# Two of the four gate units of each layer by seven block products, in two pieces between the attention's steps

**Profile.** How to read it: one execution, slowest core, us unless ns; L and a number is a source line. 1 busy time by engine, 2 the same in 40 slices (tenths; PEclk the granted TensorE clock), 3 DMA queues, 4 the chain that set the end, 5 groups by cost and what they waited for, 6 DMA issues and landing times.

```text
span 3089.5 us, 80656 instructions
## 1 busy us (share of the span) xinstructions
PE 3053.5 (99%) x36584; PEld 2625.7 (85%) x36584; DVE 1440.8 (47%) x2838; ACT 486.1 (16%) x1192; POOL 53.8 (2%) x87
## 2 busy tenths in 40 slices
PE   9999999999999999999998999999999999999998
PEld 7886894978699999999998967898995976999894
DVE  4454556544401110111014565767555565677655
ACT  1240110042111111111111101211110101121110
POOL 0000000000000000000000000000000000000000
PEclk9999999999999999999999999999999999999999
DMA  6524443432799999999996444435344444434442
GB/s 248 184 94 163 167 172 146 179 137 102 289 424 418 426 426 427 426 427 426 426 426 264 163 157 181 162 137 182 146 164 174 166 157 168 175 137 164 164 163 89
DMA packets 63101, 714.21 MB, mean 231 GB/s; under 512 B 7568, under 2 KB 9232, under 8 KB 11888
## 3 DMA queue, kind: packets, MB, share of 16 engines
q1 hardware_dynamic: 59040, 700.48, 57.6%
q0 software_dynamic: 1152, 8.02, 0.7%
q10 hardware_dynamic: 2768, 3.70, 0.5%
HBM read 709.29 MB, written 1.05 MB: 230 GB/s over the span
## 4 chain that ended last, share of the span: by engine, by line
PE 95%; DVE 3%; POOL 1%; ACT 1%; issue 0%; DMA 0%; POOLq 0%; SPq 0%; DVEq 0%; ACTq 0%
PE psum L702 29%; PE psum L816 20%; PE psum L913 16%; PE psum L836 10%; PE psum L923 8%; PE psum L1531 2%; PE psum L1218 1%; PE psum L943 1%; PE psum L979 1%; POOL statistics L620 1%; PE psum L881 1%; PE psum L1379 1%; PE psum L740 1%; PE psum L736 1%; PE psum L1050 1%; PE psum L888 0%
## 5 line engine op out<-in xcount | busy, mean ns | idle before, releaser
L702 PE MATMUL psum<-arena,weight_ring 128*128 128x128 f32 (+1 forms) x5312 | 720.2, 297 | 0.0
L702 PEld LDWEIGHTS psum<-arena,weight_ring 128*128 128x128 f32 x5312 | 680.6, 192 | 32.1 <-issue 4.1
L913 PE MATMUL psum<-arena,weight_ring 128*64 128x80 f32 x14336 | 530.4, 233 | 0.3 <-issue 0.3
L913 PEld LDWEIGHTS psum<-arena,weight_ring 128*64 128x64 f32 x14336 | 510.3, 137 | 6.7 <-issue 6.5
L2054 DVE TENSOR_TENSOR arena<-arena,psum 128x80 f32<-128x80 f32 x224 | 53.4, 238 | 689.8 <-ACT arena L1597 689.8
L923 PE MATMUL psum<-arena,weight_ring 128*64 128x80 f32 x7168 | 281.7, 233 | 1.4 <-issue 1.4
L816 PE MATMUL psum<-weight_ring,arena 128*128 128x128 f32 x2400 | 276.2, 275 | 0.0
L816 PEld LDWEIGHTS psum<-weight_ring,arena 128*128 128x128 f32 x2400 | 272.0, 192 | 0.0
L923 PEld LDWEIGHTS psum<-arena,weight_ring 128*64 128x64 f32 x7168 | 263.1, 137 | 1.7 <-issue 1.7
L702 PE MATMUL psum<-weight_ring,arena 128*128 128x256 f32 (+4 forms) x892 | 200.3, 384 | 0.0
L702 PEld LDWEIGHTS psum<-weight_ring,arena 128*128 128x128 f32 x892 | 160.7, 190 | 36.8 <-issue 15.0
(11 more groups left out here) (356 smaller groups left out, 2967.5 us busy)
## 6 DMA issues: line engine op xcount, KB each, us to landing
weight_ring<-in_experts SPq DMA_DIRECT2D x224, 1536.0 KB, 13.1
weight_ring<-in_ffn_up SPq DMA_DIRECT2D x44, 2048.0 KB, 7.7
weight_ring<-in_second_wide SPq DMA_DIRECT2D x42, 2048.0 KB, 7.8
weight_ring<-in_first_wide SPq DMA_DIRECT2D x34, 2048.0 KB, 8.3
weight_ring<-in_ffn_down SPq DMA_DIRECT2D x20, 2048.0 KB, 7.7
weight_ring<-in_dense_up SPq DMA_DIRECT2D x11, 2048.0 KB, 7.7
weight_ring<-in_dense_down SPq DMA_DIRECT2D x5, 2048.0 KB, 7.5
weight_ring<-in_ffn_down SPq DMA_DIRECT2D x4, 1024.0 KB, 5.2
```

What stands on the lines that cost most here:

```text
L702: m = pe.matmul(o, lhs, rhs, start=i == 0, stop=i == len(terms) - 1)
L913: mm = pe.matmul(psum[g * STRIP:(g + 1) * STRIP, q % 4, m * CAP:(m + 1) * CAP], w[:, m, k, g * STRIP:(g + 1) * STRIP], chosen[:, k, :], st ...
```

**Timings so far.**

| | before |
|---|---|
| median of 3 runs | 3091.69 us (3091.17 to 3092.77) |
| profiled execution, its own time | 3091.24 us |
| its span | 3089.5 us |
| PE busy | 3053.5 us (99%) |
| DVE busy | 1440.8 us (47%) |
| ACT busy | 486.1 us (16%) |
| chain that ended last | PE 95%, DVE 3%, POOL 1%, ACT 1% |
| layer 0's attention, 139 to 150 us | PE 11.00, DVE 6.59, ACT 5.50 us of 11 |
| the same, 150 to 180 us | PE 30.00, DVE 17.72, ACT 16.21 us of 30 |
| the same, 180 to 200 us | PE 20.00, DVE 8.45, ACT 7.61 us of 20 |

**Task.**

```python
def _mixer(h, pos, rel_table, w_in, b_gate, lq1, lk1, lq2, lk2, lam_init, diff_subln_g,
           mla_q_norm_g, w_uq, mla_kv_norm_g, w_ukv, w_branch_diff, w_branch_mla, w_out):
    B, S, _ = h.shape
    z = h @ w_in
    dq, dk, dv, cq, ckv, kr, gl = jnp.split(z, IN_SPLIT_IDX, axis=-1)
...
    o_a = _diff_attention(dq.reshape(B, S, DIFF_HEADS, 2, DIFF_HEAD_DIM),
...
    o_b = _mla(cq, ckv, kr, pos, mla_q_norm_g, w_uq, mla_kv_norm_g, w_ukv)
    g = jax.nn.sigmoid(gl + b_gate)
    g_a, g_b = g[..., :D_MODEL], g[..., D_MODEL:]
    m = g_a * (o_a @ w_branch_diff) + g_b * (o_b @ w_branch_mla)
```

**Modification.** The second and the fourth gate unit of each layer (gate4 to 7 and gate12 to 15) are computed as seven products of half-sized blocks (the tokens, the inner dimension and the tiles of a unit are each cut in two, so that a matmul has 128 columns where it had 256), in two pieces: `gates1` and `gates3` with four of the seven products, `gates1_end` and `gates3_end` with three. `GATES1` now places them so that steps 4, 9 and 11 have no gate product. VectorE makes four sums of weight blocks and seven joins for each such unit; ScalarE copies one of the products. The joins come in `gate_work(i)`, which is called at the end of VectorE's iteration i, behind the scores of map i and the weights of map i-1. The token sums that the dk, dv and dq products use stay in place until `gates3_end` has been multiplied, and the loading of `ln_mix` waits for that.

```diff
-GATES1 = spread(1, 1, 1, 1, 1, 1, 1, 1, 1, 2, 2, 2, 1, 0, 0)
+GATE_SEVENS = order("gates1", "gates3")
+GATES1 = [("gate0",), ("gate1", "gate2"), ("gate3",), ("gates1",), (), ("gates1_end",), ("gate8",), ("gate9", "gate10"), ("gate11",), (), ("gates3",), (), ("gates3_end",), (), ()]
+GATE_COPIES = order(*[name for names in GATES1 for name in names if name[-4:] != "_end"])
+GATE_UNIT = {name: int(name[5:]) if name[:5] == "gates" else int(name[4:]) // 4 for name in GATE_COPIES}
...
-    *attention_order(MAPS1, GATES1, "gate"),
+    *attention_order(MAPS1, GATES1, ""),
...
-    **{f"gate{n}": ("gate", n + 1) for n in range(2 * KT)}, o_turn0=("oT", 1), o_turn1=("oT", 2),
+    **{name: ("qkv_copied", 7 + n) for n, name in ((n, name) for name, n in GATE_COPIES.items() if name not in GATE_SEVENS)},
+    **{part: ("gate", 7 * n + count) for name, n in GATE_SEVENS.items() for part, count in ((name, 3), (f"{name}_end", 7))}, o_turn0=("oT", 1), o_turn1=("oT", 2),
...
-        qkv_tokens = [view(kb, KT * SEQ, "p (j k t) -> p j k t", j=4, k=KT // 2) for kb in (85, 64)]
+        layer_tokens = view(89, KT * SEQ, "p (j k t) -> p j k t", j=4, k=KT // 2)
+        gate_first = view(84, SEQ)
...
+        def gate_weights(j):
+
+            return extra[2 + j // 2][:, j % 2 * GEMM // 4:(j % 2 + 1) * GEMM // 4].rearrange("p (k m c) -> p k m c", k=KT // 2, m=2)
...
-                    pool.wait_ge(*f["full"].by(0, JOBS1[0]["dv1_end"] + 1))
-                else:
-                    pool.wait_ge(*f["x"].by(0))
+                pool.wait_ge(*f["full"].by(l, JOBS1[l]["gates3_end"] + 1))
...
+                def gate_products(name, w):
+
+                    def of_weights(i, kk):
+                        return lambda m, k: w[:, kk * KT // 2 + k, (2 * m + i) * P:(2 * m + i + 1) * P]
+
+                    def of_sums(j):
+                        return lambda m, k: gate_weights(j)[:, k, m, :]
+
+                    def of_tokens(kk, h):
+                        return lambda k: xT[:, kk * KT // 2 + k, h * P:(h + 1) * P]
+
+                    def of_token_sums(j):
+                        return lambda k: layer_tokens[:, j, k, :]
+
+                    if name in GATE_SEVENS:
+                        pe.wait_ge(*landed(c, 0))
+                        terms = ((of_weights(0, 0), of_tokens(0, 0)), (of_weights(0, 1), of_tokens(1, 0)),
+                                 (of_sums(1), of_token_sums(1)), (of_sums(2), of_token_sums(2)))
+                    else:
+                        terms = ((of_sums(0), of_token_sums(0)), (of_sums(3), of_tokens(1, 1)), (of_weights(1, 1), of_token_sums(3)))
+                    for j, (weight, token) in enumerate(terms):
+                        if name in GATE_SEVENS and j == 2:
+                            pe.wait_ge(*gates_summed(l, 4 * GATE_SEVENS[name] + 4))
+                        for m in range(2):
+                            at = j * SEQ + m * P
+                            mm = product([(pair(J, name)[:, at:at + P], weight(m, k), token(k)) for k in range(KT // 2)])
+                    mm.then_inc(f["full"].sem, 1)
...
                 for i in range(MAPS1 + 3):
-                    for n in GATES1[i]:
-                        pe.wait_ge(*banks_free(f"gate{n}", l))
-                        if n % 4 == 0:
-                            pe.wait_ge(*landed(c, 0))
-                        at = n % 4 * P
+                    for name in GATES1[i]:
+                        pe.wait_ge(*banks_free(name, l))
                         w = slot(c, KT, 512)
-                        product([(pair(J, f"gate{n}")[:, 0:SEQ], w[:, k, at:at + P], xT[:, k, :]) for k in range(KT)]).then_inc(f["full"].sem, 1)
-                        if n % 4 == 3:
+                        if name[:5] == "gates":
+                            gate_products(name, w)
+                            last = name[-4:] == "_end"
+                        else:
+                            n = int(name[4:])
+                            if n % 4 == 0:
+                                pe.wait_ge(*landed(c, 0))
+                            at = n % 4 * P
+                            product([(pair(J, name)[:, 0:SEQ], w[:, k, at:at + P], xT[:, k, :]) for k in range(KT)]).then_inc(f["full"].sem, 1)
+                            last = n % 4 == 3
+                        if last:
...
+                def copy_gates(names):
+
+                    for name in names:
+                        if name[-4:] == "_end":
+                            continue
+                        act.wait_ge(*f["full"].by(l, J[name] + 1))
+                        if name in GATE_SEVENS:
+                            if GATE_SEVENS[name] > 0:
+                                act.wait_ge(*f["gate"].by(l, 7 * GATE_SEVENS[name] - 5))
+                            place = gate_first
+                        else:
+                            n = int(name[4:])
+                            place = gate1[n // KT][:, n % KT, :]
+                        nc.scalar.copy(place, pair(J, name)[:, 0:SEQ]).then_inc(f["qkv_copied"].sem, 1)
...
+                def sum_gate_weights(name, parts):
+
+                    c = l * (DENSE_START + FFN_UNITS) + 10 + int(name[5:])
+                    n = GATE_SEVENS[name]
+                    w = slot(c, KT, 512).rearrange("p k (m i c) -> p k m i c", m=2, i=2)
+
+                    def of(kk, i):
+                        return w[:, kk * KT // 2:(kk + 1) * KT // 2, :, i, :]
+
+                    for part in parts:
+                        if part == 0:
+                            dve.wait_ge(*landed(c, 0))
+                            before = "dv1_end" if n == 0 else f"{list(GATE_SEVENS)[n - 1]}_end"
+                            dve.wait_ge(*f["full"].by(l, J[before] + 1))
+                            v.tensor_tensor(gate_weights(0), of(0, 1), of(1, 1), ALU.add).then_inc(qkv["summed"].sem, 1)
+                        elif part == 1:
+                            v.tensor_tensor(gate_weights(2), of(0, 0), of(0, 1), ALU.subtract).then_inc(qkv["summed"].sem, 1)
+                        elif part == 2:
+                            dve.wait_ge(*gates_summed(l, 4 * n + 1))
+                            v.tensor_tensor(gate_weights(1), gate_weights(0), of(0, 0), ALU.subtract).then_inc(qkv["summed"].sem, 1)
+                        else:
+                            dve.wait_ge(*gates_summed(l, 4 * n + 3))
+                            v.tensor_tensor(gate_weights(3), of(1, 0), gate_weights(1), ALU.subtract).then_inc(qkv["summed"].sem, 1)
+
+                def merge_gates(half):
+
+                    name = half[0:6]
+                    n, u = GATE_SEVENS[name], int(name[5])
+                    group = pair(J, half).rearrange("p (j m t) -> p j m t", j=4, m=2)
+                    tiles = gate1[u // 2][:, 4 * (u % 2):4 * (u % 2) + 4, :].rearrange("p (m i) t -> p m i t", m=2)
+                    first = gate_first.rearrange("p (m t) -> p m t", m=2)
+
+                    def place(i, h):
+                        return tiles[:, :, i, h * P:(h + 1) * P]
+
+                    def join(o, x, y, sign=ALU.add):
+                        v.tensor_tensor(o, x, y, sign).then_inc(f["gate"].sem, 1)
+
+                    if half == name:
+                        dve.wait_ge(*f["qkv_copied"].by(l, 6 + GATE_COPIES[name] + 1))
+                        join(place(1, 1), first, group[:, 2])
+                        join(place(0, 0), first, group[:, 1])
+                        dve.wait_ge(*f["gate"].by(l, 7 * n + 1))
+                        join(place(1, 0), place(1, 1), group[:, 3])
+                    else:
+                        dve.wait_ge(*f["full"].by(l, J[half] + 1))
+                        join(place(0, 1), place(1, 1), group[:, 0])
+                        dve.wait_ge(*f["gate"].by(l, 7 * n + 4))
+                        join(place(1, 1), place(1, 0), group[:, 0])
+                        join(place(0, 1), place(0, 1), group[:, 1])
+                        dve.wait_ge(*f["gate"].by(l, 7 * n + 5))
+                        join(place(1, 0), place(1, 0), group[:, 2], ALU.subtract)
+
+                def gate_work(i):
+
+                    sevens = list(GATE_SEVENS)
+                    for name in GATES1[i]:
+                        if name[:5] == "gates":
+                            merge_gates(name)
+                    for at, parts in ((i, (0, 1)), (i - 1, (2, 3))):
+                        for name in GATES1[at] if at >= 0 else ():
+                            if name[-4:] == "_end" and name != f"{sevens[-1]}_end":
+                                sum_gate_weights(sevens[GATE_SEVENS[name[0:6]] + 1], parts)
+
+                sum_gate_weights(list(GATE_SEVENS)[0], range(4))
                 for i in range(MAPS1 + 1):
                     if i == PAIRS1 and l == 0:
                         dve.wait_ge(*once["bias"].by(0))
@@ -2307,6 +2427,7 @@
                         weigh_diff(i - 1)
                     elif i > 0:
                         weigh_pair(i - 1)
```

(30 more changed lines are left out.)

**After the run.** The edit cost 1.2% of the run time.

The changed kernel took 3130.4 us (median of 4 runs, 3128.51 to 3131.53) against 3092.23 us before (3091.17 to 3093.4). The ratio is 1.0123, with a 95% interval of 1.0105 to 1.014: slower by 38 us. The forecast had the direction, but 3130.4 us lies outside its range of 3105 to 3122 us.

A forecast was written before the change was run, and what follows sets the result against it. The prediction took TensorE to have nearly no gap in attention, with VectorE's order causing new waits. Waits of 15.6 us a layer, less 3.45 saved and about 1 already there, gave 22 us in both layers: 3114 us, between 3105 and 3122.

The forecast's parts named there:

- Seven products save 3.45 us a layer: TensorE in attention: a gate unit by seven block products takes 12.09 us instead of 13.8, saving 6.9 us in all.
- TensorE waits for PSUM pairs behind the joins, for 15.6 us a layer with the empty steps: In each layer's attention, five TensorE waits of 3.6, 4.5, 4.5, 2.5 and 0.5 us, for joins or undivided weights.
- The strongest way to the other side: In attention, PSUM waits mostly hidden, so only the removed matmuls show: 3085 us; chance of faster 0.03.
- adding idle time at face value, at an unchanged clock: In attention, 15.6 us of waits less 3.45 saved and about 1 already there: 11.2 us a layer, no clock term.

**Why the prediction had the direction right and the size wrong.**

**Main cause.** The changed kernel is 38 us slower because TensorE stands idle for 16 us in each layer's attention (1.55 us before), and because its granted clock falls to 0.50 in or just behind the three long waits among them (3.48, 4.47 and 4.42 us). These three stand where TensorE needs a pair of PSUM banks that VectorE frees only by its joins, with the softmax work of that step ahead of them in VectorE's order, and with only the scores, the turn and the values of one step to multiply in the meantime. Both losses are consequences of where the pieces and the joins were put, not of the seven products. A kernel with the same instructions, but with the joins ahead of the softmax work and with a piece in each step from 2 to 12, took 3085.39 us, a ratio of 0.9977 to the kernel before. Between these two, with 642 matmul records in both, layer 0's attention differs by 21.20 us: 15.00 us of idle time (15.99 - 0.99) and 6.20 us of matmuls at a lower clock (97.20 - 91.00).

**Seven products save 3.45 us a layer: right.** The forecast took 13.8 us for a unit of four tiles by eight products and 12.09 us by seven. Its 3.45 us a tile is not half of the 7.07 us that it named (3.54) but the step from one tile's start to that of the job behind it. With the pieces spread the attention became 3.49 us shorter in both layers, and the kernel 6.9 us faster (3092.26 to 3085.39).

**TensorE waits for PSUM pairs behind the joins, for 15.6 us a layer with the empty steps: right but for the place of the smallest.** The forecast gave 3.6 us before the scores of map 4, 4.5 before the gate tile gate8, 2.5 before the turn of map 7 (for divided weights, in an empty step), 4.5 before the scores of map 11 and 0.5 before the turn of map 11. The trace had 3.48, 4.47, 2.66, 4.42 and 0.31 us, 15.34 us together. The last stood before map 10's product with the values and not before the turn of map 11: that product is the fourth job after `gates3_end`. The reading that made this possible was not of busy shares, for VectorE was busy 52 of 95 us there before, but of order: which job is four places behind each piece, and what VectorE does first. Moving the joins alone, ahead of the softmax work, gave back 25 of the 38 us (3130.4 to 3105.41). The empty steps alone, with plain eight products and no joins, cost 15 us (3107.18 against 3092.26). These two are not shares of the 38 us that add up: with the joins moved, two more turns a layer wait for divided weights (1.71 and 2.65 us). The joins left late with no step emptied were not run.

**The strongest way to the other side: did not occur.** It had the PSUM waits mostly hidden and only the saved matmuls showing, for 3085 us. No wait was hidden in the changed kernel. That time came only once the joins and the pieces had been moved.

**The step that failed: adding idle time at face value, at an unchanged clock.** The forecast's sum had no term for the clock, and gave no reason for leaving it out. It took 15.6 us of waits less 3.45 saved and 1 already there, 11.2 us a layer. The attention grew by 17.71 and 18.22 us. The missing 6.5 and 7.0 us are the clock: 0.92 and 0.91 over the two stretches, with 6.20 us more of matmul time in layer 0 than at full clock (97.20 against 91.00) and 6.73 in layer 1 (97.74 against 91.01). Scores and turn behind the wait of 3.48 us took 0.80, 1.07 and 1.54 us, and 0.50, 0.61 and 0.87 us one step later. Two layers make about 13 us, and 3114 + 13 = 3127 us would have been near the 3130.4 measured. This could have been seen in the kernel before: it has one idle time of 7.42 us behind the experts, and the granted clock from 1658 to 1662 us, right behind it, is 0.50 (the column behind the engines' busy times):

```profile
1657.92 1.97 PE L1352 MATMUL psum<-identity,arena 128*128 128x128 f32 x8 [7.42 <-DVE arena L2125]
...
1658.00:1662.00 4.00, 3.45 (x14) 2.98 (x15) 3.86 (x9) 1.14 (x4) 1.63 (x2) 0.50 1.01 424
```

I read the clock only in the attention, where it was 1.00 and TensorE idled 1.55 us in all.

**That idle time is what lowers the clock: shown, within limits.** A kernel with plain eight products and waits of 3.25 and 3.66 us had half speed behind three of its four such waits (one run). With the pieces spread and no wait over 0.7 us the block products ran at 1.00. The length of a wait does not settle it alone: waits of 2.65 us were followed by a fall in some places and not in others, and a wait of 3.25 us in one layer and not in the other. What decides it in between was not resolved. The Trainium skill, page "TensorE: Matmul & The Clock Gate", section "HAM oscillation — how this bites in real kernels", tells of a kernel that falls back to the slow clock at each recurring wait for a DMA. The trace of the changed kernel agrees for its six waits of 3.48 us and more: the clock fell to 0.50 at each, five times before the wait had ended and once 0.9 us behind it. The one wait of 3.25 us that nothing slow followed shows that a recurring wait need not do it each time.

**What is left of the 38 us.** In the profiled executions the span grew by 37.2 us: 35.93 in the two attentions, 1.27 less at the start, where the first weights landed 0.47 us earlier (5.94 for 6.41) and the matmuls on them took 0.8 us less, and 2.5 in the experts and just behind them. These last two were seen in one execution of each kernel and were not tested; of the 2.5 us about 1.3 lie right behind the idle time of 7.42 us that both kernels have, where the slow clock lasted longer.

**What to carry to other kernels.**

When work that fills gaps is handed to a second engine in part, ask of each piece which job needs its buffer next and what stands ahead of the read-out in the other engine's order: here joins of 1.1 to 1.5 us held TensorE for 3.5 to 4.5 us, and had room right before the softmax work. Keep a piece of filler in each step that turns weights which were just divided, for steps 4, 9 and 11 without one cost 1.7 to 2.7 us each, with the joins early; step 1, which turns nothing, was left empty at no such cost. And price a new idle time of TensorE above its length, here from 2.65 us on in some places and from 3.48 us on in all: in the changed kernel 16 us of idle time cost 6 to 7 us of slower matmuls on top.

**What the runs showed of the hardware.**

- The granted clock fell to 0.50 at or just behind 5 of 12 waits of 2.65 and 2.66 us (four kernels taken together), at 3 of 4 waits of 3.25 to 3.67 us in the kernel with plain products and longer idle, and at all 6 waits of 3.48 to 4.47 us in the changed kernel. It did not fall at the four of 1.71 us.
- The same idle time need not cost the same: with 7.67 us idle in both layers, the kernel with plain products and empty steps had 93.47 us of matmul time at a clock of 1.00 in layer 0, and 96.47 us at 0.97 in layer 1.
- A fall can come in the wait or about a microsecond behind it. The changed kernel's wait of 4.42 us ended with scores at full speed in layer 0 (0.50 us, the turn 0.9 us later slow) and at half speed in layer 1 (0.81 us). Behind a wait of 2.65 us in the kernel with plain products and empty steps (it ended at 713.80 us) the turn took its usual 0.52 us, and the gate tiles from 714.87 us on were slow.
